# MLP up-projection computed feature-major, both token parts in one moving operand, groups alternating over eight PSUM banks

**Profiler page.** The page is one execution under the profiler, slowest core; times in us unless marked ns, Lnnn a source line. Parts: engine busy times, 40 slices in busy tenths (PEclk is TensorE's granted clock), DMA queues, the critical chain, the costliest instruction groups (busy, mean ns, idle before and its releaser), DMA issues.

```text
span 2400.2 us, 30548 instructions
## 1 busy us (share of the span) xinstructions
PE 2379.8 (99%) x11988; PEld 2024.3 (84%) x11988; DVE 1627.1 (68%) x2082; ACT 1166.3 (49%) x1491; POOL 0.2 (0%) x4
## 2 busy tenths in 40 slices
PE   9999999999999999999999999999999999999998
PEld 9989787888888888888888888888888888888887
DVE  5775657676676676676667777556767567765776
ACT  5443545544534534446544433445655355544554
POOL 0000000000000000000000000000000000000000
PEclk9999999999999999999999999999999999999999
DMA  7444556888888888874887887654555555555554
GB/s 253 155 162 154 191 202 235 277 280 295 276 283 294 277 284 290 276 270 150 314 299 273 297 285 274 223 205 160 190 187 190 194 185 191 187 193 192 188 182 156
DMA packets 153149, 550.37 MB, mean 229 GB/s; under 512 B 17968, under 2 KB 19248, under 8 KB 152112
## 3 DMA queue, kind: packets, MB, share of 16 engines
q1 hardware_dynamic: 151920, 546.32, 66.3%
q10 hardware_dynamic: 1088, 2.10, 0.3%
HBM read 546.24 MB, written 2.11 MB: 228 GB/s over the span
## 4 chain that ended last, share of the span: by engine, by line
PE 96%; DVE 2%; ACT 1%; issue 1%; DMA 0%; SPq 0%; DVEq 0%; ACTq 0%
PE bank L439 21%; PE bank L441 21%; PE bank L440 21%; PE bank L420 7%; PE mis L420 7%; PE mis L424 3%; PE bank L424 3%; PE bank L406 2%; PE bank L407 2%; PE bank L408 2%; PE mis L439 2%; PE mis L441 2%; PE mis L440 2%; PE mis L523 1%; PE mis L683 1%
## 5 line engine op out<-in xcount | busy, mean ns | idle before, releaser
L1179 DVE TENSOR_TENSOR wlo<-raw,whi 128x1024 fp32r<-128x1024 f32 x824 | 1004.8, 1224 | 699.1 <-ACT whi L766 698.4
L766 ACT ACTIVATE whi<-raw 128x1024 fp32r<-128x1024 f32 x824 | 869.4, 1059 | 1086.7 <-PE bank L441 691.5
L439 PE MATMUL bank<-whi,xs 128*128 128x512 f32 x1152 | 454.5, 395 | 1.9 <-issue 1.9
L441 PE MATMUL bank<-wlo,xs 128*128 128x512 f32 x1152 | 449.5, 390 | 0.0
L440 PE MATMUL bank<-whi,xs 128*128 128x512 f32 x1152 | 449.0, 390 | 0.0
L439 PE MATMUL bank<-whi,hs 128*128 128x512 f32 x1060 | 413.1, 390 | 1.6 <-DVE wlo L1179 1.6
L441 PE MATMUL bank<-wlo,hs 128*128 128x512 f32 x1060 | 412.5, 389 | 0.0
L440 PE MATMUL bank<-whi,hs 128*128 128x512 f32 x1060 | 412.4, 389 | 0.0
L439 PEld LDWEIGHTS bank<-whi,xs 128*128 128x128 f32 x1152 | 216.6, 188 | 46.2 <-issue 2.3
L441 PEld LDWEIGHTS bank<-wlo,xs 128*128 128x128 f32 x1152 | 216.6, 188 | 45.5
L440 PEld LDWEIGHTS bank<-whi,xs 128*128 128x128 f32 x1152 | 216.9, 188 | 43.9
(11 more groups left out here) (206 smaller groups left out, 2015.2 us busy)
## 6 DMA issues: line engine op xcount, KB each, us to landing
raw<-wstream SPq DMA_DIRECT2D x824, 512.0 KB, 4.4
aring<-astream SPq DMA_DIRECT2D x192, 512.0 KB, 5.2
x<-xt ACTq DMA_DIRECT2D x4, 512.0 KB, 8.7
gvb<-gvrow SPq DMA_DIRECT2D x8, 256.0 KB, 5.7
gate<-gate_rows SPq DMA_DIRECT2D x2, 1024.0 KB, 8.5
out<-acc SPq DMA_DIRECT2D x2, 640.0 KB, 3.6
pw<-poolw SPq DMA_DIRECT2D x1, 1024.0 KB, 8.0
silu_c<-rows SPq DMA_DIRECT2D x1, 1024.0 KB, 5.2
```

Of the source, the lines that this page charges most:

```text
L439: pe.matmul(o, h, whi[:, slot, c], start=first and k == 0, stop=False)
L441: mm = pe.matmul(o, h, wlo[:, slot, c], start=False, stop=last and k == UK - 1)
L766: act.activation(whi[:, slot, :], raw[:, slot, :], ACT.Copy).then_inc(hi_ready, 1)
L1179: dve.tensor_tensor(wlo[:, slot, :], raw[:, slot, :], whi[:, slot, :].bitcast(F32), ALU.subtract).then_inc(lo_ready, 1)
```

**Old kernel.**

| | before |
|---|---|
| median of 3 runs | 2400.8 us (2398.82 to 2401.34) |
| the profiled execution's own time | 2402.0 us |
| its span in the profile | 2400.2 us |
| TensorE products (PE), busy | 2379.8 us (99%) |
| TensorE weight loads (PEld), busy | 2024.3 us (84%) |
| VectorE (DVE), busy | 1627.1 us (68%) |
| ScalarE (ACT), busy | 1166.3 us (49%) |
| the chain that ended last | PE 96%, DVE 2%, ACT 1% |
| mean granted TensorE clock | 0.997 |
| read from memory | 546.24 MB |

**Reference program.**

```python
def rmsnorm(x, w):
    xf = x.astype(jnp.float32)
    r = xf * lax.rsqrt(jnp.mean(xf * xf, axis=-1, keepdims=True) + EPS)
    return (r * w.astype(jnp.float32)).astype(x.dtype)
...
        x = x + rmsnorm(mix, norm_mix_post[l])
        h = rmsnorm(x, norm_mlp_pre[l])
        ff = jnp.square(jax.nn.relu(h @ w_mlp_in[l])) @ w_mlp_out[l]
        x = x + rmsnorm(ff, norm_mlp_post[l])
```

**Change tried.** The up-projection's 16 groups of the MLP run through `wide_unit`, with the weights as the stationary operand and `xs`, high and low part side by side, as the moving one. A group writes four banks, and the MLP's groups alternate between the four banks `bank` and the four banks `mis`. The result lies feature-major in two halves of each bank: ScalarE copies the second half out (`up_low_parts`), VectorE adds the first (`up_sums`), applies ReLU and multiplies with the row of reciprocal norms (`up_relus`), ScalarE squares and writes the high part, VectorE the low part (`up_squares`, `up_lo`). `hidden_to_features` is no longer called in the MLP. The row of reciprocal norms (`rsb`) is made by TensorE after the seventh unit of the first group (`rs_row`).

```diff
@@ -114,6 +114,8 @@
         rsb = place("rsb", o_t + KB, [P, T])
         t0 = place("t0", o_t + 2 * KB, [P, 2, NC])
         t1 = place("t1", o_t + 6 * KB, [P, 2, NC])
+        up_t = place("up_t", o_t + 2 * KB, [P, MT, T])
+        up_r = place("up_r", o_t + 6 * KB, [P, MT, T])
         gvb = place("gvb", o_t, [P, NC])
         wide = place("wide", o_vs, [P, 2 * NC])
         vs = place("vs", o_vs, [P, 2, NC])
...
@@ -298,7 +303,7 @@
 
         def sum_bank(j, b):
 
-            if j < G_FF:
+            if not (G_MLP <= j < G_AV or j >= G_FF):
                 return bank[2 * (j % 2) + b]
             return (bank, mis)[j % 2][b]
 
...
@@ -471,7 +476,7 @@
                     elif token:
                         token_unit(src, UK * u, n + u, u == 0, u == units - 1, [sum_bank(j, b) for b in range(2)],
                                    None if u else second)
-                    elif j >= G_FF:
+                    elif j >= G_MLP:
                         wide_unit(UK * u, n + u, u == 0, u == units - 1, (bank, mis)[j % 2], None if u else second)
                     else:
                         feature_unit(UK * u, n + u, u == 0, u == units - 1, 2 * (j % 2))
...
@@ -597,9 +602,9 @@
                 for _ in range(times):
                     pe.matmul(mis[3][:, 0:P], operand[:, :], operand[:, :], start=True, stop=True)
 
-            def rs_row():
-
-                pe.wait_ge(rsw_ready, 1)
+            def rs_row(n):
+
+                pe.wait_ge(rsw_ready, n)
                 for b in range(2):
                     mm = pe.matmul(mis[3][:, b * P:(b + 1) * P], rsw[:, b, :], eye[:, :], start=True, stop=True)
                 mm.then_inc(rsb_made, 1)
...
@@ -647,24 +652,19 @@
             enter(1)
             for q in range(4):
                 for p in range(4):
-                    j, hg = G_MLP + 8 * q + p, 4 * q + p
-
-                    def between(u, q=q, p=p, hg=hg):
+                    j = G_MLP + 8 * q + p
+
+                    def between(u, q=q, p=p):
                         if q == 0 and p == 0:
                             entering(1)(u)
-                        if u == 2 and p:
-                            if hg >= 3:
-                                pe.wait_ge(hid_lo, 2 * (hg - 2))
-                            hidden_to_features(hg - 1, 2 * ((hg - 1) % 2))
-                    group(j, xs, wait=normed(1), between=between)
+                            if u == 6:
+                                rs_row(2)
+                    if q == 0 and p == 1:
+                        pe.wait_ge(rsb_ready, 2)
+                    group(j, xs, token=False, wait=normed(1), between=between)
                 for g in range(4):
                     j = G_MLP + 8 * q + 4 + g
-
-                    def between(u, q=q, g=g):
-                        if g == 0 and u == 2:
-                            pe.wait_ge(hid_lo, 2 * (4 * q + 2))
-                            hidden_to_features(4 * q + 3, 2)
-                    group(j, hs, wait=lambda u: (hid_lo, 8 * q + u + 1), between=between, by_halves=q == 3 and g == 3)
+                    group(j, hs, wait=lambda u: (hid_lo, 8 * q + u + 1), by_halves=q == 3 and g == 3)
 
             busy(42, eye)
             enter(2)
...
@@ -999,17 +999,20 @@
                 for b in range(2):
                     square_sum(wide[:, :], x[:, b, h * 1024:(h + 1) * 1024], ssq[:, s, b, h:h + 1])
 
-            def relu2(j, hg):
+            def up_low_parts(j, hg):
                 act.wait_ge(unit_used, evac_at(j))
                 if hg:
-                    act.wait_ge(tr_done, 2 * hg)
-                for b in range(2):
-                    act.activation(t0[:, b, :], bank[2 * (j % 2) + b][:, :], ACT.Relu, scale=rs[:, S_X1, b:b + 1]
-                                   ).then_inc(bank_free, 1)
-                for b in range(2):
-                    act.wait_ge(bank_free, 2 * j + b + 1)
-                    ins = act.activation(t1[:, b, :], t0[:, b, :], ACT.Square)
-                ins.then_inc(tok_ready, 1)
+                    act.wait_ge(hid_lo, 2 * hg)
+                for m in range(MT):
+                    act.activation(up_t[:, m, :], (bank, mis)[j % 2][m][:, T:], ACT.Copy).then_inc(up_low, 1)
+
+            def up_squares(hg, tile):
+                act.wait_ge(up_relu, hg + 1)
+                act.activation(up_t[:, :, :], up_r[:, :, :], ACT.Square).then_inc(up_square, 1)
+                act.wait_ge(up_square, hg + 1)
+                for m in range(2):
+                    act.activation(hs[:, tile + 2 * m:tile + 2 * m + 2, 0:T], up_t[:, 2 * m:2 * m + 2, :], ACT.Copy
+                                   ).then_inc(hid_hi, 1)
 
             def y_squares(g):
                 for b in range(2):
...
@@ -1023,20 +1026,23 @@
                     j, hg = G_MLP + 8 * q + p, 4 * q + p
 
                     def after(i, j=j, p=p, hg=hg):
-                        if j == G_MLP and i in (4, 5):
-                            x_squares(S_X1, i - 4)
-                            if i == 5:
+                        if j == G_MLP and i in (3, 4):
+                            x_squares(S_X1, i - 3)
+                            if i == 4:
                                 sums_read(S_X1)
+                        if j == G_MLP and i == 5:
+                            root(S_X1)
                         if j == G_MLP and i == 6:
-                            root(S_X1)
-                            act.wait_ge(rs_ready, S_X1 + 1)
-                        if i == 3 and p:
-                            hidden_hi(hg - 1, 4 * (p - 1), 2 * ((hg - 1) % 2))
-                    body(j, lambda: relu2(j, hg), after=after, done=RING if j == G_MLP else 0)
+                            act.wait_ge(rsb_made, 2)
+                            act.activation(rsb[:, :], mis[3][:, 0:T], ACT.Copy).then_inc(rsb_ready, 1)
+                        if i == 1 and p:
+                            up_squares(hg - 1, 4 * (p - 1))
+                    body(j, None, after=after, done=RING if j == G_MLP else 0)
+                    up_low_parts(j, hg)
                 for g in range(4):
                     def after(i, q=q, g=g):
-                        if i == 3 and g == 0:
-                            hidden_hi(4 * q + 3, 12, 2)
+                        if i == 1 and g == 0:
+                            up_squares(4 * q + 3, 12)
                         if q == 3 and g == 3 and i == 5:
                             sqrt_table()
                     body(G_MLP + 8 * q + 4 + g, (lambda g=g: y_squares(g)) if q == 3 else None, after=after,
...
@@ -1521,14 +1527,38 @@
 
             features(1, joined, G_MLP, first=lambda i: split(first_unit(G_MLP) + RING - 1) if i == 0 else None)
 
+            def up_sums(j, hg):
+
+                for m in range(MT):
+                    dve.wait_ge(up_low, hg * MT + m + 1)
+                    ins = dve.tensor_tensor(up_t[:, m, :], (bank, mis)[j % 2][m][:, 0:T], up_t[:, m, :], ALU.add)
+                    if m % 2:
+                        ins.then_inc(bank_free, 1)
+
+            def up_relus(j, hg):
+                dve.wait_ge(bank_free, 2 * j + 2)
+                dve.wait_ge(rsb_ready, 2)
+                if hg:
+                    dve.wait_ge(up_square, hg)
+                f = rsb[:, :].rearrange("p (o t) -> p o t", o=1).to_broadcast([P, MT, T])
+                dve.scalar_tensor_tensor(out=up_r[:, :, :], in0=up_t[:, :, :], scalar=0.0, in1=f,
+                                         op0=ALU.max, op1=ALU.mult).then_inc(up_relu, 1)
+
+            def up_lo(hg, tile):
+                for m in range(2):
+                    dve.wait_ge(hid_hi, 2 * hg + m + 1)
+                    c = slice(tile + 2 * m, tile + 2 * m + 2)
+                    dve.tensor_tensor(hs[:, c, T:2 * T], up_t[:, 2 * m:2 * m + 2, :], hs[:, c, 0:T].bitcast(F32),
+                                      ALU.subtract).then_inc(hid_lo, 1)
+
             def add_up(j, q, g):
                 dve.wait_ge(unit_used, evac_at(j))
                 for b in range(2):
                     o = acc[:, b, g * NC:(g + 1) * NC]
                     if q:
-                        ins = dve.tensor_tensor(o, bank[2 * (j % 2) + b][:, :], o, ALU.add)
+                        ins = dve.tensor_tensor(o, sum_bank(j, b)[:, :], o, ALU.add)
                     else:
-                        ins = dve.tensor_copy(o, bank[2 * (j % 2) + b][:, :])
+                        ins = dve.tensor_copy(o, sum_bank(j, b)[:, :])
                     ins.then_inc(bank_free, 1)
 
             def take_mlp(j, g):
...
@@ -1551,19 +1581,27 @@
                     j, hg = G_MLP + 8 * q + p, 4 * q + p
 
                     def after(i, j=j, p=p, hg=hg):
+                        if j == G_MLP and i == 4:
+                            variance(S_X1, 2)
                         if j == G_MLP and i == 5:
-                            variance(S_X1, 2)
-                        if j == G_MLP and i == 6:
                             inverse(S_X1)
```

(39 more changed lines are left out.)

**Outcome.** New time over old: 1.0017, so close to no change.

| | before | after |
|---|---|---|
| median | 2400.19 us (2397.98 to 2401.95, 12 runs) | 2403.33 us (2401.61 to 2405.39, 12 runs) |
| ratio to before | | 1.0017, 95% interval 1.0010 to 1.0024 |
| span of the profiled execution | 2400.2 us | 2403.1 us |
| VectorE busy | 1627.1 us | 1667.0 us |
| ScalarE busy | 1166.3 us | 1169.5 us |

The change makes the kernel 3.1 us slower by the medians. 2398 us was forecast.

The account below looks back on a forecast made before the run. The prediction took the tensor engine to bound the kernel in the MLP stage. It summed 2400.8 - 14.9 (transposes) + 11.2 (new form) + 1 (wait for the row) = 2398 us, range 2394 to 2404.

Parts of the forecast that it names:

- the forecast's other terms: MLP up-projection: 14.9 us of tensor time removed with the transposes, 11.2 us given back by the new form, net 3.7 us gained.
- 14.9 us of transposes removed: MLP stage: 16 batches of eight transposes, 0.93 us each, leave TensorE, 14.9 us in all, all on the path.
- 11.2 us given back by the wide groups: MLP up groups: eight products and weight loads per block instead of six; sixteen groups at 0.70 us more cost 11.2 us.
- I estimate a wait of 0 to 2 us, once: First MLP up group, after the seventh unit: TensorE waits for the row of reciprocal norms, entered with 1 us.
- then VectorE: End of the row's chain: after two square sums and two weight conversions on ScalarE, about 1.06 us each, VectorE follows.
- The rival that was named: MLP group boundaries: in-order VectorE delivers one unit late, about 1 us for each of 16 groups, near 2413 us; slower 0.14.

**Why the prediction was wrong.**

**The main cause.** The change is 3.1 us slower (ratio 1.0017, interval 1.0010 to 1.0024) because TensorE stands still once, for 4.8 us, in the MLP's first up group. There it waits for the operand of the row of reciprocal norms, which it has to transpose in the new form. It then works through the row and the first half of the last unit at half clock. Together this costs about 7 us, more than the 3.7 us that the forecast's other terms gain. The forecast was 2398 us, a gain of 2.8 us, and the sign was wrong. That 2403.33 us still lies within the 2394 to 2404 us written down is no merit of the mechanism.

**What was right: 14.9 us of transposes removed.** The forecast took 0.93 us for each of 16 batches of eight transposes, all of it on the path. **Also right: 11.2 us given back by the wide groups.** It took 0.70 us more for each of 16 groups, read from a later stage of the kernel that already ran in this form. Measured was 22.46 us for an up group in the MLP, against 21.76 us for the products of a token-major one. All groups but the first became 4.35 us faster in the trace (689.39 to 685.04 us); 15 times 0.70 less 14.9 us is 4.4 us.

**What failed: "I estimate a wait of 0 to 2 us, once".** This is the wait for the row, which the forecast entered with 1 us; with all that comes with the row it measured about 7 us. The kernel with everything of the change except the row (no wait for it, no transposes of it, and the hidden values scaled by another norm's row) took 2395.8 us, 3.5 us less than its own kernel before (ratio 0.9987, interval 0.9978 to 0.9995), where the whole change lost 3.1 us. In the trace of the change, TensorE takes 11.16 us for the last three weight blocks of the first group with the row between them (395.98 to 407.14 us). Three blocks at 1.404 us take 4.21 us, so the row costs 6.95 us. Three parts of it can be read. The wait itself is 4.78 us. The four small transposes take 0.36 us where the clock is full. The half clock costs 1.65 us: the transposes take 0.87 us instead of 0.36, and the block behind them 2.54 us instead of 1.40. That leaves 0.16 us unassigned. With 7 us in place of 1 us the forecast's own terms give a loss of 3.3 us, against 3.1 us measured.

**Why the term was too small.** The forecast followed the chain through ScalarE's passes and then wrote "then VectorE", as if VectorE took the reciprocal at once. But VectorE took its work in the order of the program here: the reciprocal stood behind a weight conversion and a modulation product and started 2.1 us after the root was there. The root in turn stood behind a weight conversion of ScalarE, for 0.7 us. The forecast also set no price for what comes behind a stop. With the root and the reciprocal put ahead of those passes and nothing else changed, the wait fell by 2.7 to 2.07 us, close to what the forecast allowed, and the kernel to 2398.68 us (ratio 0.9998). With the square sums moved ahead as well, into gaps of ScalarE, the wait for the row was gone, the computation being the same: 2396.38 us (ratio 0.9989, interval 0.9980 to 0.9998).

**The half clock.** The granted clock was 1.00 ahead of the stop and from 398 to 402 us, while TensorE stood, 0.52 in the two microseconds of 402 to 404 us in which TensorE resumed, 0.63 in the next two, and 1.00 after that. The kernel without the row kept 1.00 from 366 to 408 us. The Trainium skill, "TensorE: Matmul & The Clock Gate", section "What's actually happening", says that an idle array is throttled to 1.2 GHz and that activity releases it; this trace agrees, with four products taking 2.05 us behind the stop and 1.09 us ahead of it. In these runs a stop on TensorE cost more than its length: the same wait alone, put into the kernel before, was 4.88 us long and made the kernel 7.4 us slower (2406.7 against 2399.33 us, ratio 1.0030).

**The rival that was named did not happen.** The forecast's way to be slower was a late weight unit at every group boundary, near 2413 us, because VectorE takes in two more passes for each up group. VectorE did work 40 us more (1667.0 against 1627.1 us busy), but TensorE waited for none of it: apart from the row the waits in the MLP are those of before, and the groups behind the first take 685.04 us with the stop and 685.05 us without. That the stop had merely filled the ring of weights is excluded by the same two numbers.

**What stays open.** Single executions of one kernel differ by up to 4.2 us, and part of that lies ahead of this place. At the entry into the MLP the clock was 0.60 for 4 us in the profile of the change and 0.59 in that of the kernel before, but 1.00 in that of the kernel without the row; the first two weight blocks took 4.41 us in the first two and 2.87 us in the third. TensorE also reached the MLP at 374.07, 374.06 and 372.70 us in the three. The profiles of the kernel before and of the change are alike in this, so it drops out of the 2.88 us between their traces of the MLP. What decides it, and how much of the spread comes from it, was not tried.

**What to carry to other kernels.**

When a change puts a new dependency on the busiest engine, follow the chain through every engine's program order, not through the durations of its own steps: ahead of a reciprocal of 0.16 us stood two passes of 1.2 us each. Issue such a chain ahead of bulk work that has slack, here weight conversions that TensorE never waited for in the MLP, and price a stop on TensorE by its length and the half clock behind it, here 1.65 to 2.6 us. It is worth asking, too, whether the value is needed at all: by the reference a positive factor of a token passes ReLU and the square as its own square, goes through the down-projection, and is divided out by the norm behind it but for EPS, and the kernel without the row took 2395.8 us.

**What the runs showed of the hardware.**

A stop of 2.07 us (the kernel with the root and the reciprocal put ahead) was already followed by half clock: 0.84, 0.50 and 0.81 in the three stretches of 2 us from 396 to 402 us, with the fall after TensorE had resumed at 396.28 us: the clock was still 1.00 from 396.5 to 397.0 us and 0.50 from 397.5 us. In the kernel before with the wait alone it was 0.50 from 397.0 us, while TensorE still stood until 398.55 us. Cutting the wait from 4.78 to 2.07 us therefore didn't save the clock's part: it is 1.65 us behind the longer stop and 1.7 us behind the shorter one.

The wide form's eight products of a weight block take 1.404 us and the token form's six 1.360 us, with the same number of columns; the difference of 0.044 us makes the 0.70 us for each group of 16 blocks. Whether it comes from the two more products, each with a weight load of its own, was not tried apart.
